# Moving five pieces of work in a four-layer decoder step: an order of matmuls, a buffer fill, a weight load, a gate, a recurrence

**Trace summary.** How to read it: one execution, slowest core, us unless ns; L and a number is a source line. 1 busy time by engine, 2 the same in 40 slices (tenths; PEclk the granted TensorE clock), 3 DMA queues, 4 the chain that set the end, 5 groups by cost and what they waited for, 6 DMA issues and landing times.

```text
span 2448.4 us, 35774 instructions; the slowest of 8 cores (2426.5 to 2448.4 us)
## 1 busy us (share of the span) xinstructions
PE 1875.9 (77%) x11769; PEld 884.0 (36%) x11769; DVE 1388.7 (57%) x1952; ACT 1106.0 (45%) x1611; POOL 861.4 (35%) x841
## 2 busy tenths in 40 slices
PE   3577676898958888988999969758764536799995
PEld 1333333443533333323333335524322213355542
DVE  1344444481217997677654533347667777555567
ACT  0111111154326666666688749326654543522222
POOL 1000000083233355555443344347233245600028
PEclk9787878898979999999999979778877768899998
DMA  9443333266341120020100087576200005621126
GB/s 165 123 120 104 103 103 103 51 202 135 84 84 19 31 52 24 26 51 20 34 16 18 10 126 116 96 186 199 58 18 18 1 0 146 193 61 35 35 68 202
DMA packets 71605, 198.30 MB, mean 81 GB/s; under 512 B 12377, under 2 KB 38055, under 8 KB 62137
## 3 DMA queue, kind: packets, MB, share of 16 engines
q0 software_dynamic: 23664, 95.96, 19.7%
q1 hardware_dynamic: 47760, 100.04, 13.3%
HBM read 214.96 MB, written 41.29 MB: 105 GB/s over the span
## 4 chain that ended last, share of the span: by engine, by line
PE 47%; DVE 23%; issue 9%; DMA 7%; ACT 6%; POOL 6%; POOLq 1%; DVEq 1%; SPq 0%; ACTq 0%; PEld 0%; PEldq 0%
PE ps L529 16%; PE ps L1309 7%; PE ps L1291 6%; DVE s_at_d L1404 4%; PE ps L365 4%; DVE s_c_uc L817 3%; DVE s_cPR L1544 3%; PE ps L1019 2%; POOL s_ln_R L454 2%; DVE s_a_c L603 2%; DMA s_ring<-wt 2%; ACT s_PT L1340 2%; PE ps L1974 2%; POOL s_ln_rs L448 2%; DMA s_XH<-xT 1%
## 5 line engine op out<-in xcount | busy, mean ns | idle before, releaser
L1340 ACT ACTIVATE s_PT<-ps 128x1024 bf16<-128x1024 f32 (+4 forms) x576 | 464.3, 826 | 183.1 <-PE ps L1293 89.4
L529 PE MATMUL ps<-s_XH,s_ring 128*128 128x416 bf16 (+1 forms) x2560 | 507.8, 365 | 46.5 <-DMA s_XH<-xT 40.6
L529 PEld LDWEIGHTS ps<-s_XH,s_ring 128*128 128x128 bf16 x2560 | 268.0, 105 | 275.7 <-issue 108.5
L365 PE MATMUL ps<-s_ring,s_G 128*128 128x512 bf16 (+1 forms) x1088 | 255.1, 392 | 86.9 <-POOL s_G L945 47.7
L1404 DVE RECIPROCAL s_at_d<-s_at_d 128x512 f32<-128x512 f32 x96 | 320.9, 3343 | 0.0
L1291 PE MATMUL ps<-s_QA,s_KA 128*128 128x512 bf16 (+3 forms) x1088 | 301.8, 342 | 23.0 <-ACT s_PT L1340 21.8
L544 ACT ACTIVATE s_a_h<-ps 128x416 f32<-128x416 f32 (+1 forms) x80 | 41.1, 514 | 475.0 <-PE ps L529 475.0
L584 DVE TENSOR_TENSOR s_a_ext<-ps,s_a_h 128x416 f32<-128x416 f32 (+1 forms) x80 | 46.7, 583 | 293.0 <-ACT s_a_h L544 293.0
L1309 PE MATMUL ps<-s_PT,s_ones 128*64 128x512 bf16 (+4 forms) x1152 | 205.6, 342 | 0.0
L1437 POOL TENSOR_TENSOR s_at_o<-s_at_o,s_GR 128x512 f32<-128x512 f32 x96 | 111.0, 1156 | 225.1 <-DVE s_at_o L1402 202.8
L1401 DVE TENSOR_SCALAR s_at_d<-ps 128x512 f32<-128x512 f32 x96 | 63.5, 661 | 214.3 <-PE ps L1309 200.0
(11 more groups left out here) (269 smaller groups left out, 3122.4 us busy)
## 6 DMA issues: line engine op xcount, KB each, us to landing
s_ring<-wt POOLq DMA_DIRECT2D x34, 1024.0 KB, 10.4
res<-s_ln_R SPq DMA_DIRECT2D x48, 512.0 KB, 2.9
s_ln_x<-res SPq DMA_DIRECT2D x48, 512.0 KB, 5.1
s_GR<-gts SPq DMA_DIRECT2D x192, 64.0 KB, 2.7
s_ln_x<-xp SPq DMA_DIRECT2D x16, 512.0 KB, 4.4
yp<-s_ln_R SPq DMA_DIRECT2D x16, 512.0 KB, 3.2
s_ln_gb<-lngb SPq DMA_DIRECT2D x4, 1024.0 KB, 10.8
rowsp<-s_b_kvr SPq DMA_DIRECT2D x16, 256.0 KB, 2.0
```

The costliest lines, as they stand in the source:

```text
L365: ins = pe.op.matmul(ps[0:n, :], lhsT=K.G[:, k, t0:t0 + n], rhs=w[:, k, :], start=(k == 0), stop=(k == 7))
L529: ins = pe.op.matmul(ps[:, 0:n], lhsT=w[:, k, q * 128:(q + 1) * 128], rhs=K.XH[:, k, t0:t0 + n], start=(k == 0), stop=(k == 7))
L1340: act.op.activation(out=t["PT"][it["k"] % 3][0:nk, :, lo:hi], in_=S[0:nk, :, lo:hi], func=AF.Exp).then_inc(*act.mark("at_p", n))
```

**Old kernel.**

| | us |
|---|---|
| timed runs, slowest core | 2446.14, 2448.43, 2455.68 |
| the profiled execution, its own time | 2449.85 |
| its span (slowest core of 8) | 2448.4 (the others 2426.5 and up) |
| input stage of A0 | 0 to 481 |
| A0 output and LayerNorm | 481 to 572 |
| layer B, projection | 572 to 703 |
| layer B, attention | 703 to 1405 |
| sample stage | 1413 to 1592 |
| layer B output | 1592 to 1700 |
| layer C, input | 1700 to 2033 |
| layer C output | 2033 to 2128 |
| A1 input, then output | 2128 to 2350, to 2448 |

**Reference program.**

```python
def short_conv_mixer(x, buf, w_in, conv_w, w_out):                 # layers A0, A1
    h, b_gate, c_gate, z = jnp.split(x @ w_in, 4, axis=-1)
    conv, new_buf = causal_dwconv(c_gate * h, buf, conv_w)         # 3 taps
    return (jax.nn.silu(z) * b_gate * conv) @ w_out, new_buf
...
def rglru_mixer(x, h0, buf, w_in, conv_w, conv_b, w_a, b_a, w_x, b_x, lam, w_out):   # layer C
    u, z = jnp.split(x @ w_in, 2, axis=-1)
    uc, new_buf = causal_dwconv(u, buf, conv_w)                    # 4 taps
    r = jax.nn.sigmoid(uc @ w_a + b_a)
    i = jax.nn.sigmoid(uc @ w_x + b_x)
    log_a = (-RG_C * jax.nn.softplus(-lam)) * r
    a = jnp.exp(log_a)
    b = jnp.sqrt(-jnp.expm1(2.0 * log_a)) * (i * uc)
    ...                                                            # h_t = a_t * h_(t-1) + b_t
    y = (jax.nn.silu(z) * h) @ w_out
```

**Modification.** Five things.

1. *Compression.* Three gather buffers instead of two: page n's gather waits for the use of page n-3, not n-2. PE's and ACT's compression steps start one unit later (five empty steps for PE, six for ACT), so a page's small matmuls stand one unit further behind its gather and its product on DVE.
2. *Attention buffers.* The five tables, the memsets and the loads of `s_QA` for slots 0 and 1 are issued in the projection stage, on POOL ahead of the weights `b_kvR1` and on SP ahead of the 16 row stores. SP waits there until all queries are in `K.G` (`bq`, (7, 4)).
3. *Stage end of the attention.* It is cut in two: every engine makes its mark, and all but PE wait. PE does z units 0 and 1 before it waits. The weights `b_z0` are issued at the start of the attention. PE, ACT and DVE do units 0 to 3 before the first sample step.
4. *Sample stage.* `silu(z)` is made as `0.5 * z * (1 + tanh(z / 2))`, on ACT a Tanh and on DVE two `scalar_tensor_tensor`, where a Silu and one product stood. From unit 4 on there are two sample steps ahead of each unit instead of one behind it.
5. *Recurrence.* The ten Exps of a pair are written between the ten U-half groups of the next pair on ACT. The minimum goes from DVE to POOL, behind POOL's square. On DVE `i * uc` (L842) stands two units behind the scans instead of one beside each.

```diff
+def stage_mark(K, E, me, stage):
     E.op.drain().then_inc(*E.mark("end_" + me, stage))
+def stage_wait(E, me, stage):
     for other in ("pe", "act", "dve", "pool", "sp"):
         if other != me:
             E.wait_ge("end_" + other, stage)
...
 def act_c(K, t):
...
+    for nb in range(C_NB + 1):
+        for i in range(10):
+            if nb < C_NB:
+                act_c_u(K, *c_units(nb)[i], t)
+            if nb > 0:
+                u, m, tt = c_units(nb - 1)[i]
+                n = TT[tt][1]
+                act.wait_ge("c_r", u)
+                act.op.activation(out=t["aa"][u % 10][:, 0:n], in_=t["aa"][u % 10][:, 0:n], func=AF.Exp, scale=t["ch"][:, m:m + 1], bias=t["ch"][:, m:m + 1]).then_inc(*act.mark("c_a", u))
         if nb > 0:
             act_c_roots(K, nb - 1, t)
+        if nb == C_NB:
+            break
...
-        for u, m, tt in c_units(nb):
-            n = TT[tt][1]
-            act.wait_ge("c_r", u)
-            act.op.activation(out=t["aa"][u % 10][:, 0:n], in_=t["aa"][u % 10][:, 0:n], func=AF.Exp, scale=t["ch"][:, m:m + 1], bias=t["ch"][:, m:m + 1]).then_inc(*act.mark("c_a", u))
-    act_c_roots(K, C_NB - 1, t)
...
-            if nb > 0:
-                u, m, tt = c_units(nb - 1)[i]
-                dve_c_min(K, u, tt, t)
-        for i in range(10):
-            if nb > 0:
+        for i in range(10 + 2):
+            if nb > 0 and i < 10:
                 u, m, tt = c_units(nb - 1)[i]
                 dve_c_scan(K, u, m, tt, t)
-            if nb < C_NB:
-                u, m, tt = c_units(nb)[i]
+            if nb < C_NB and i >= 2:
+                u, m, tt = c_units(nb)[i - 2]
                 dve_c_iu(K, u, tt, t)
...
                 pool.op.tensor_tensor(out=t["rt"][u % 10][:, 0:n], in0=t["aa"][u % 10][:, 0:n], in1=t["aa"][u % 10][:, 0:n], op=ALU.mult).then_inc(*pool.mark("c_a2", u))
+                pool.wait_ge("c_a2", u)
+                pool.op.tensor_scalar(out=t["rt"][u % 10][:, 0:n], in0=t["rt"][u % 10][:, 0:n], scalar1=1.0, scalar2=None, op0=ALU.min).then_inc(*pool.mark("c_min", u))
...
 def pool_b_proj(K, b, t, early):
...
+    pool_at_early(K, early)
     pool_weights(K, "b_kvR1", 2)
...
 def sp_b_proj(K, b, t, early):
...
         sp.op.dma_start(out=K.d_wins[s_, 0:508, :], in_=K.d_winbuf[s_, 4:512, :]).then_inc(*K.mark("bwinc", 0, 16))
+    sp_at_early(K, early)
...
+def pool_at_early(K, t):
     pool = K.pool
     for name, dram in (("tri", K.d_ttri), ("tcm", K.d_tcm), ("tq", K.d_tq), ("sn", K.d_tsn), ("mq", K.d_tmq)):
...
     pool.op.memset(t["KCbd"][:, :, :], 0.0).then_inc(*pool.mark("iz"))
-    for i in range(3):
+    for i in (2, 0, 1):
         pool.op.memset(t["QA"][i][:, :, :], 0.0).then_inc(*pool.mark("qz", i))
     for k in range(2):
+        pool_at_slopes(K, t, k)
+def pool_attn(K, t):
+    pool = K.pool
+    pool_weights(K, "b_z0", 2)
...
+def sp_at_early(K, t):
...
     sp.wait_ge("nm0")
+    sp.wait_ge("bq", (7, 4))
     for k in range(2):
+        sp_at_load(K, t, k)
...
-    return dict(c, C8=[sb(f"cC{i}", [128, 2048], F32, es) for i in range(2)], ...
+    return dict(c, C8=[sb(f"cC{i}", [128, 2048], F32, es) for i in range(3)], ...
...
-        if n >= 2:
-            pool.wait_ge("cX", n - 2)
-        gather_pages(K, c["C8"][n % 2][:, :], K.d_kvc[:, :], c["idx"][:, n:n + 1], f"cG{n % 2}", n)
+        if n >= 3:
+            pool.wait_ge("cX", n - 3)
+        gather_pages(K, c["C8"][n % 3][:, :], K.d_kvc[:, :], c["idx"][:, n:n + 1], f"cG{n % 3}", n)
...
 (pe_comp)
-    for _ in range(4):
+    for _ in range(5):
         yield
...
 (act_comp)
-    for _ in range(5):
+    for _ in range(6):
         yield
...
+Z_ALL = Z_UNITS + [(m, 4) for m in range(8)]
+def z_steps(i):
+    if i < 4 or i > 32:
+        return 0
+    return 3 if i == 4 else 1000 if i == 32 else 2
...
 def pe_b_z(K, thread):
     pe = K.pe
-    pump(thread, 2)
-    for m, tt in Z_UNITS + [(m, 4) for m in range(8)]:
+    pe.wait_ge("at_ev", UNITS[-1]["bri"])
+    for i, (m, tt) in enumerate(Z_ALL):
+        if i == 2:
+            stage_wait(pe, "pe", "b_attn")
+        pump(thread, z_steps(i))
...
-        if tt < 4:
-            pump(thread, 1)
...
 (act_b_z)
-        act.op.activation(out=tmp[i % 3][:, 0:n], in_=K.psum(("bz", m, tt))[:, 0:n], func=AF.Silu).then_inc(*K.act.mark("b_sz", (m, tt)))
+        act.op.activation(out=tmp[i % 3][:, 0:n], in_=K.psum(("bz", m, tt))[:, 0:n], func=AF.Tanh, scale=0.5).then_inc(*act.mark("b_t", i))
...
 (dve_b_z)
-        dve.wait_ge("b_sz", (m, tt))
-        dve.op.tensor_tensor(out=gsl, in0=gsl, in1=tmp[i % 3][:, 0:n], op=ALU.mult).then_inc(*K.dve.mark("b_gz", i))
+        dve.wait_ge("b_t", i)
+        dve.op.scalar_tensor_tensor(out=x, in0=x, scalar=1.0, in1=K.psum(("bz", m, tt))[:, 0:n], op0=ALU.add, op1=ALU.mult).then_inc(*dve.mark("b_s", i))
+        dve.wait_ge("b_s", i)
+        dve.op.scalar_tensor_tensor(out=gsl, in0=x, scalar=0.5, in1=gsl, op0=ALU.mult, op1=ALU.mult).then_inc(*dve.mark("b_gz", i))
...
 def pool_b_z(K, thread):
-    pool_weights(K, "b_z0", 2)
     pump(thread, 1000)
...
 (layer_B, after the attention's programs)
-            stage_ends(K, "b_attn")
+            for E, me in K.streams():
+                stage_mark(K, E, me, "b_attn")
+                if me != "pe":
+                    stage_wait(E, me, "b_attn")
```

165 lines of the change are left out of this document (78 added, 87 removed).

**Forecast.** TensorE's waits for DVE's product, and the lower clock behind them, were taken to bound A0, with order deciding elsewhere. Gains of 173.6 + 22 + 29 + 55 = 279.6 from 2449.85 gave 2170 us, range 2130 to 2218.

**Outcome.** New time over old: 0.897, so faster.

| | before | after |
|---|---|---|
| median of the timed runs, us | 2447.85 | 2198.15 |
| the profiled execution's own time | 2449.85 | 2195.58 |
| its span | 2448.4 | 2193.2 |

The ratio is 0.897 (95% interval 0.895 to 0.899): 10.3% faster. The forecast was 2170 with a range of 2130 to 2218. The time lies inside it, 28 us above the forecast value. Executions in which one half of the chip was granted a lower clock, as the one at 2267.54 of the four behind the median, stand in the medians of this document and are left out of its ratios.

The account below looks back on a forecast made before the run.

Parts of the forecast that it names:

- A0: Input stage with compression: one unit of slack removes TensorE's wait and lower clock, a unit takes 6.4 us, 173.6 us less.
- The rival of gathers at 7.9 us a unit: A0's input becomes bound by page gathers, 48 us are lost, 2218 in all; chance 0.12.
- Attention buffers: Start of attention: with tables, memsets and loads done in the projection, PE begins as the stage ends, 22 us less.
- Sample stage: End of attention and sample stage: z units made ahead, Tanh without table loads, two steps a unit; 29 us less, bounds 5 and 36.
- TensorE's work (1551): Sample stage: PE's remaining 129 us of busy time, from 1422, end the stage at 1551 if nothing waits.
- the gathers (1559): Sample stage: page gathers of 3.25 us bound the steady part; with the ten units left, the end is at 1559.
- The rival in which the gathers are slower: Sample stage: gathers take 4.1 us each instead of 3.25, the gain is 5 us, 2194 in all; chance 0.10.
- a contended layer C: DVE and POOL's shared path leaves only the Exps' 21 us of the recurrence's gain, 2204 in all; chance 0.10.
- Tanh: Sample stage gate: removes table loads if it shares Exp's table; otherwise 2.6 us of loads within each 6.5, no change.
- Layer C: Recurrence: woven Exps 21, minimum moved to POOL 12, later products in the scan half 22; together 55 us less, bounds 26 and 78.
- the 0.4 of the forecast: Recurrence, U half: POOL's operations slow DVE's taps by 0.4 of their own length.
- The 2178: Total if POOL's whole 0.56 us minimum blocks DVE's taps: step 3.43 us, that edit saves 5 instead of 12.

Follow-up runs that it names:

- delay4: The changed kernel with the compression's small matmuls one unit earlier again, as before the change, still with three gather buffers: 2383.47 us.
- gate_late: The changed kernel with VectorE making the gate's products one sample step later, behind the next step's key copy: 2166.05 us.

**Why the prediction was right, and where it was wrong.**

**A0, right.** The mechanism was the forecast one: the product was late by less than a unit, and one unit of slack took both the wait and the lower clock away. delay4 brings both back alone. The size was 181.9 instead of 173.6. TensorE reaches its first page 2.1 us earlier (80.84 instead of 82.94). The 35 units from there to the last matmul take 219.8 us instead of the 223.5 of the sum, as a page's small matmuls cost about 0.65 us where I took 0.8. And 2.7 us are a misreading: the sum set the end of the last matmul against the end of the chain in the earlier trace rows (480.08), where the last matmul had ended at 482.77. The rival of gathers at 7.9 us a unit fell: even two buffers are enough. I had called the third buffer a condition of the gain, and it isn't one.

**Attention buffers, right:** 23.0 against 22. The 8 loads ahead of the row stores cost the projection nothing that shows. This edit was not undone alone.

**Sample stage, wrong,** and this is the 28 us between forecast and result: 29 us less were forecast, and the stage took as long as before on core 4 and 6.4 us longer in the mean of the cores. The step that failed is "DVE's second instruction for each gate, 0.6 us, lies beside: it was busy for 61.51 of 165". The share of busy time said nothing about the order: VectorE is in order, and the products stand ahead of the copies on which the next scores wait. The forecast looked for the bound in TensorE's work (1551) and in the gathers (1559), and as bounds both fit gate_late, with its DMA share near 1 in the steady part: it takes 156.2 us, and in the mean of the cores 24.5 less than the kernel before, most of the forecast 29. What was missing is the chain transposes, copy, scores, in which two steps in a row have no z unit between them to cover it. The rival in which the gathers are slower (2194) came near in time by luck, for a reason that is not its own; in the changed kernel the DMA share over the stage was 0.70, lower than the 0.76 before. It is luck for the forecast as well that the whole time stayed inside its range: the range had been drawn for slower gathers and a contended layer C, and neither is what used it up.

**Tanh, right in effect, wrong in its price.** The forecast held the table loads harmless with two steps to a unit; they would have cost 36 us on the slowest core and 29 in the mean.

**Layer C, right in sum** (52.1 against 55): Exps 19.4 (21), scans 21.8 (22), and the minimum 5.5 (12), where both the GpSimd price (1.39 us, not 0.56) and the last pair (3.9 us given back) were missed. The taps did better beside it than the longer minimum would suggest: 3.12 us of GpSimd cost them 0.87, where by the 0.4 of the forecast it would have been 1.2.

The rule of the Trainium skill that the forecast weighed ("SBUF — State Buffer", "Who interferes with whom": a VectorE instruction with two SBUF inputs and a GpSimd instruction that reads SBUF exclude each other) is borne out in two places, and not in a third. In the sample stage the product with two inputs from SBUF (L2044) takes 1.86 us beside a copy of 1.05 and 0.69 alone, while L2042, with one input from PSUM, keeps its 0.69. It is nearly the whole copy that is added; the product had begun 0.26 us ahead of the copy and was the one that grew. In the scan half L862 takes 1.36 beside a GpSimd product that still had 0.91 us to run. For the taps, which have two inputs from SBUF as well, the two engines do not exclude each other: that would make a step of 2.17 + 3.12 = 5.3 us, and it is 3.21. Three taps lost 0.87 us to 3.12 us of GpSimd, and GpSimd's square was stretched too (1.01 to 1.21). Here the measurement decides. The 2178 that the forecast set beside its sum by this rule took 0.56 us for the minimum, which takes 1.39; and the sum that it gives is 2177.

**What to carry to other kernels.**

An engine that works in order is not free because it is idle half the time: before work is moved beside a chain, look at which instruction of the chain stands behind it in that engine's program, and for how long the new one waits for its own input. When a wait is shorter than a unit of independent work, move the waiting instruction by one unit and look at the buffers only afterwards. Of several edits made together measure each by its undoing: here one unit more of lag carried 182 of 254 us, and one of the edits made with it (the third buffer) next to nothing. And read a stage on all cores before calling it unchanged: the one core shown here hid a loss of 6 us.

**What the runs showed of the hardware.**

- The same minimum of 128x416 takes 0.72 us on VectorE and 1.37 us in the mean on GpSimd, and a square 1.02 to 1.07 there.
- A ScalarE that has time for two table loads of 1.283 us in each round still lengthens the stage, by 36 us on the slowest core and 29 in the mean of eight, for 46 loads (against a Tanh that needs none and one VectorE product more), if the activation behind the load is in the chain that others wait for.
- TensorE's granted clock follows the waits: with 31 waits, 113 to 129 us in all, between units of dense matmuls it was 0.79 to 0.80 in the mean, without them 0.99 to 1.00, for the same matmuls. In the sample stage it was 0.83 with 37 us of waits for VectorE's copies and ScalarE's exponentials, 0.88 with 18, and 0.92 with about 1.
- Two sample pages to a z unit bring the DMA engines to a share of 1 at 160 GB/s once the key copies no longer wait behind the gate's products; before that it was 0.85 at 134 GB/s.
